# Scaling x tiles in place and turning them plainly, with a new order of work in the first stage of a decoder layer

### What is the reference?

```python
def rms_norm(x, g):
    xf = x.astype(jnp.float32)
    y = xf * lax.rsqrt(jnp.mean(xf * xf, axis=-1, keepdims=True) + EPS)
    return (y * g.astype(jnp.float32)).astype(x.dtype)

def decoder_layer(x, c, h0_re, h0_im, conv_past, p):
    mod = jax.nn.silu(c) @ p['w_ada'] + p['b_ada']          # 6 x 1024 columns
    shift_m, scale_m, gate_m, shift_f, scale_f, gate_f = jnp.split(mod[:, None, :], 6, axis=-1)
    h = rms_norm(x, p['norm1_g']) * (1 + scale_m) + shift_m
    z = h @ p['w_in']
    ...
    y5, h_re, h_im = s5_scan(s5_u, h0_re, h0_im, ...)        # s5_u: first 512 columns of z
    ...                                                      # gMLP branch, gates, projection, ConvFFN, final norm
```

### Which lines change?

The diagonal matrices are gone. VectorE multiplies each x tile in place by its rows' factors (`scale`), and TensorE turns it by a transpose against the identity. The lists of all engines get a new order: `mod(2)` and `mod(3)` come earlier, x tiles 4 to 7 are loaded after the third modulation product instead of the fourth, the `la` copies are mixed with the squares, table 0 is made among the evictions of block 3, the `KC` banks differ, the sample tile is turned into other banks, modulation rows use two weight buffers, two table angles move into the scan loop, and rows, past rows and final rows move within it.

Parts of the diff:

```diff
-B7 = ["states", "row0", "row1", "row2", "row3", "past0", "row4", "past1", "fin0", "row5", "past2", "row6", "past3", "row7", "fin1", "fin2",
+B7 = ["states", "row0", "row1", "row2", "row3", "past0", "row4", "fin0", "row5", "past1", "past2", "row6", "fin1", "past3", "row7", "fin2",
       "fin3", "finp"]
-KC_BANK = [1, 2, 3, 3, 4, 5, 4, 5]
+KC_BANK = [3, 6, 7, 3, 4, 5, 4, 5]
...
+    wrow = [wad[1], at(nc, "w_row", [128, 8, 512], BF16, LA_AT)]
...
-            e.wait_ge(s_mps, 4)
+            e.wait_ge(s_mps, 3)
             for t in range(4, NX):
                 e.dma_start(out=xt[t][:], in_=K.x[t * 128:(t + 1) * 128, :]).then_inc(s_x[t], 16)
...
                     for tt in range(4):
                         t = 4 * b + tt
                         if k == 0:
                             e.wait_ge(s_dg, t + 1)
-                        ins = e.matmul(pb[g % 3][:, tt * 128:(tt + 1) * 128], xt[t % NX][:, k * 128:(k + 1) * 128], dg[t % 4][:], start=True, stop=True)
+                        ins = e.transpose(pb[g % 3][:, tt * 128:(tt + 1) * 128], xt[t % NX][:, k * 128:(k + 1) * 128], ident[:])
...
             la_turn(0)
+            mod(2)
             la_turn(1)
             kc(0)
             kc(1)
-            mod(2)
+            mod(3)
             la_turn(2)
+            turn(0, 0)
             la_turn(3)
+            turn(0, 1)
             kc(2)
-            mod(3)
-            turn(0, 0)
             la_turn(4)
-            turn(0, 1)
...
             y(1, 7)
+            fin_rows(1)
+            past(3)
+            y(2, 0)
+            la(7)
+            y(2, 1)
+            y(2, 2)
+            y(2, 3)
             row(7)
-            fin_rows(1)
-            y(2, 0)
-            y(2, 1)
-            la(7)
-            for j in range(2, 8):
+            for j in range(4, 8):
                 y(2, j)
...
             def block_evict(b, half):
                 for k in range(4 * half, 4 * half + 4):
                     evict(b, k)
-                    if b < 3 and k % 2:
-                        square(4 * (b + 1) + k // 2)
-                    if b == 2 and k == 7:
-                        square(16)
+                    after = (1, 3, 5, 7) if b == 0 else (3, 5, 6, 7)
+                    if b < 3 and k in after:
+                        square(4 * (b + 1) + after.index(k))
+                    if b == 3 and half:
+                        table(0, k - 4)
                 if half and b < 3:
                     root(b + 1, 4)
-                if half and b == 2:
-                    root(4, 1)
...
-            for t in range(4):
-                square(t)
-            root(0, 4)
...
-            for i in range(4):
-                la(i)
+            square(0)
+            square(1)
+            la(0)
+            square(2)
+            square(3)
+            la(1)
+            root(0, 4)
+            la(2)
             block_evict(0, 0)
+            la(3)
+            block_evict(0, 1)
             la(4)
-            block_evict(0, 1)
...
-            def diag(b, m):
+            def scale(b, m):
                 e.wait_ge(s_sd, b + 1)
                 e.reciprocal(ss(4 * b, m), ss(4 * b, m)).then_inc(s_rc, 1)
-                if b:
-                    e.wait_ge(s_tr, 8 * b)
                 e.wait_ge(s_rc, b + 1)
                 for t in range(4 * b, 4 * b + m):
-                    e.tensor_scalar(dg[t % 4][:], ident[:], ss(t), None, ALU.mult).then_inc(s_dg, 1)
+                    e.tensor_scalar(xt[t % NX][:], xt[t % NX][:], ss(t), None, ALU.mult).then_inc(s_dg, 1)
...
             wp_group(0)
             wp_group(1)
+            wp_group(2)
+            modulation()
+            scale(0, 4)
             kc(0)
             kc(1)
-            wp_group(2)
-            modulation()
-            diag(0, 4)
+            wp_group(3)
+            scale(1, 4)
             kc(2)
-            wp_group(3)
             lc_group(0)
-            diag(1, 4)
-            factors()
-            table_angle(0)
-            diag(2, 4)
             lc_group(1)
+            scale(2, 4)
             kc(3)
             states()
-            diag(3, 4)
+            factors()
+            scale(3, 4)
+            scale(4, 1)
+            table_angle(0)
             lc_group(2)
+            sample()
             lc_group(3)
-            diag(4, 1)
-            sample()
-            for qq in range(1, 4):
-                table_angle(qq)
+            table_angle(1)
...
+                if u < 2:
+                    table_angle(u + 2)
```

More of the change, by code:

```diff
@@ L155, in stage_s5 @@
     mk = run(HS_AT)
+    CTr = mk("CTr", [128, 16, 16]); CTi = mk("CTi", [128, 16, 16]); nCTi = mk("nCTi", [128, 16, 16])
+    mk = run(HS_AT + 4352)
     F = mk("F", [128, 2, 16, 16])
-    CTr = mk("CTr", [128, 16, 16]); CTi = mk("CTi", [128, 16, 16]); nCTi = mk("nCTi", [128, 16, 16])
-    dg = [mk("dg%d" % i, [128, 128]) for i in range(4)]
     rows = at(nc, "st_mod_rows", [128, 2048], F32, ROWS_AT)
@@ L228, in stage_s5 @@
     s_x = [K.sem("a_x_slot%d" % i) for i in range(NX)]
-    s_sq, s_sd, s_rc, s_dg = K.sem("a_sumsq"), K.sem("a_std"), K.sem("a_rstd"), K.sem("a_diag")
+    s_sq, s_sd, s_rc, s_dg = K.sem("a_sumsq"), K.sem("a_std"), K.sem("a_rstd"), K.sem("a_scaled")
+    s_trs = K.sem("a_sample_turned")
     s_tr, s_eva, s_smp = K.sem("a_turned"), K.sem("a_hT"), K.sem("a_sample_gained")
     s_ups, s_ua = K.sem("u_psum"), K.sem("u_evict")
-    s_rw, s_ba = K.sem("r_wada_in"), [K.sem("r_bada_slot%d" % i) for i in range(2)]
+    s_rw, s_ba = [K.sem("r_wada_slot%d" % i) for i in range(2)], [K.sem("r_bada_slot%d" % i) for i in range(2)]
     s_mst, s_mrow, s_mo = K.sem("r_step"), K.sem("r_row"), [K.sem("r_out_slot%d" % i) for i in range(2)]
@@ L252, in y_bank, with w_slot, w_count @@
         return j if j < 7 else 0
+    def w_slot(j):
+        return 1 if j in (5, 7) else 0
+    def w_count(j):
+        return (j - 3) // 2 if j in (5, 7) else min(j + 1, 6)
     def mrow_at(j):
-        return mrow_f if j < 3 else mrow[j % 2]
+        return mrow_f if j < 2 else mrow[j % 2]
     def bada_at(j):
-        return bada_f if j < 3 else bada[j % 2]
+        return bada_f if j < 2 else bada[j % 2]
     def u_count(q, b):
@@ L345, in load_w @@
             def load_w(j):
-                if j:
+                if j == 0:
+                    e.wait_ge(s_mps, 4)
+                elif j < 5:
                     e.wait_ge(s_b7, B7_AT["row%d" % (j - 1)])
+                elif j == 5:
+                    e.wait_ge(s_sps, 4)
                 else:
-                    e.wait_ge(s_mps, 4)
+                    e.wait_ge(s_b7, B7_AT["row%d" % (j - 2)])
                 c0 = 2048 + j * 512
-                e.dma_start(out=wad[1][:], in_=cw(K.wada[:, c0:c0 + 512])).then_inc(s_rw, 16)
+                e.dma_start(out=wrow[w_slot(j)][:], in_=cw(K.wada[:, c0:c0 + 512])).then_inc(s_rw[w_slot(j)], 16)
             def load_b(j):
-                if j == 3:
-                    e.wait_ge(s_tr, 34)
+                if j == 2:
+                    e.wait_ge(s_trs, 2)
                 c0 = 2048 + j * 512
@@ L377, in _ @@
             for j in range(8):
-                if j < 7:
+                if j < 4:
                     load_w(j + 1)
+                elif j < 6:
+                    load_w(j + 2)
                 row(j)
@@ L382, in _ @@
                     load_b(j + 1)
+                if j == 3:
+                    load_w(5)
             e.wait_ge(s_tfree, 4)
@@ L437, in turn @@
                         e.wait_ge(s_modT, 2)
-                    elif g < 3:
-                        e.wait_ge(s_kc, g)
-                    else:
+                    elif g >= 3:
                         e.wait_ge(s_eva, g - 2)
@@ L450, in turn_sample @@
                 e.wait_ge(s_dg, 17)
-                e.wait_ge(s_eva, 32)
+                e.wait_ge(s_la, 8)
                 for k in range(8):
-                    ins = e.matmul(pb[k // 4][:, (k % 4) * 128:(k % 4 + 1) * 128], xt[0][:, k * 128:(k + 1) * 128], dg[0][:], start=True, stop=True)
+                    ins = e.transpose(pb[4 + k // 4][:, (k % 4) * 128:(k % 4 + 1) * 128], xt[0][:, k * 128:(k + 1) * 128], ident[:])
                     if k % 4 == 3:
-                        ins.then_inc(s_tr, 1)
+                        ins.then_inc(s_trs, 1)
             def b7_begins(name):
@@ L463, in states_turn @@
                 e.wait_ge(s_st, 64)
-                e.wait_ge(s_CT, 7)
+                e.wait_ge(s_kc, 3)
                 for pr in range(16):
@@ L481, in kc @@
                 sg, jj = tau_place(KC_ORDER[n])
-                if n < 2:
-                    e.wait_ge(s_wp, 2)
-                elif n == 2:
+                e.wait_ge(s_wp, 2 * sg + 2)
+                if n == 0:
                     e.wait_ge(s_wc, 4)
+                elif n < 3:
+                    e.wait_ge(s_CT, 7)
                 elif n == 3:
-                    e.wait_ge(s_kc, 3)
+                    e.wait_ge(s_kc, 1)
                 elif n < 6:
```

(155 more changed lines are left out.)

### What does the profiler show before the change?

How to read it: one execution, slowest core, us unless ns; L and a number is a source line. 1 busy time by engine, 2 the same in 40 slices (tenths; PEclk the granted TensorE clock), 3 DMA queues, 4 the chain that set the end, 5 groups by cost and what they waited for, 6 DMA issues and landing times. The chain is left out here.

```text
span 1127.6 us, 19055 instructions; the slowest of 8 cores (1117.9 to 1127.6 us)
## 1 busy us (share of the span) xinstructions
PE 1034.3 (92%) x6632; PEld 559.0 (50%) x6632; DVE 738.6 (66%) x1193; ACT 519.2 (46%) x741; POOL 295.1 (26%) x270
## 2 busy tenths in 40 slices
PE   4677698887999999999999999999999999998996
PEld 4676464455555544444444444444444555454443
DVE  6664788774666555555699777776226999996222
ACT  5467436563444454454455544443114555552111
POOL 1001212315100301110210455553224543442222
PEclk9989889898999999999999999999999999998999
DMA  9786423579500524561598899985235544630232
GB/s 155 115 216 150 72 37 60 87 129 108 70 1 2 57 38 70 71 127 38 187 295 191 152 131 127 128 103 71 93 118 125 73 54 68 81 43 13 94 112 94
DMA packets 128427, 111.58 MB, mean 99 GB/s; under 512 B 33284, under 2 KB 114980, under 8 KB 128268
## 3 DMA queue, kind: packets, MB, share of 16 engines
q0 software_dynamic: 102576, 52.47, 37.5%
q1 hardware_dynamic: 25756, 57.88, 16.4%
HBM read 142.83 MB, written 19.41 MB: 144 GB/s over the span
## 5 line engine op out<-in xcount | busy, mean ns | idle before, releaser
L1983 PE MATMUL pp<-hT,gy_region 128*128 128x512 bf16 (+1 forms) x1376 | 300.8, 378 | 3.6 <-PEq L1685 1.4
L1983 PEld LDWEIGHTS pp<-hT,gy_region 128*128 128x128 bf16 x1376 | 132.5, 97 | 163.4 <-issue 5.0
L1995 PE MATMUL pp<-wdn,aT 128*128 128x512 bf16 x748 | 162.9, 381 | 0.0
L1894 POOL TENSOR_TENSOR aT<-Cg,Cv 128x1024 bf16<-128x1024 f32 (+1 forms) x44 | 103.4, 2350 | 159.5 <-DVE Cv L2092 97.1
L1995 PEld LDWEIGHTS pp<-wdn,aT 128*128 128x128 bf16 x748 | 73.5, 98 | 88.7 <-issue 1.6
L2046 ACT ACTIVATE junk<-x1t 128x1024 bf16<-128x1024 f32 x17 | 18.0, 1056 | 140.6 <-POOL x1t L1906 140.6
L2019 ACT ACTIVATE Cv<-pp,bcv,wc 128x1024 f32<-128x1024 f32 (+1 forms) x44 | 52.9, 1202 | 63.3 <-PE pp L1983 63.3
L2019 ACT ACTIVATE Cg<-pp,bcv,wc 128x1024 f32<-128x1024 f32 (+1 forms) x44 | 52.8, 1201 | 53.7 <-PE pp L1983 53.6
L1906 POOL TENSOR_TENSOR x1t<-x1t,yt 128x512 f32<-128x512 f32 x34 | 43.0, 1265 | 125.8 <-DVE yt L2135 125.8
L1623 DVE SCALAR_TENSOR_TENSOR tB<-tB,tZ 128x512 f32<-128x512 f32 (+1 forms) x40 | 24.4, 611 | 71.8 <-ACT tZ L1509 71.8
L1441 PE MATMUL pp<-hT,wga 128*128 128x512 bf16 (+1 forms) x320 | 65.4, 347 | 0.0
(11 more groups left out here) (348 smaller groups left out, 1899.3 us busy)
## 6 DMA issues: line engine op xcount, KB each, us to landing
gy_region<-w_up POOLq DMA_DIRECT2D x44, 512.0 KB, 8.1
wad<-w_ada POOLq DMA_DIRECT2D x12, 1024.0 KB, 12.5
xt<-x SPq DMA_DIRECT2D x17, 512.0 KB, 9.1
x1t<-x_scratch SPq DMA_DIRECT2D x17, 512.0 KB, 3.3
y<-x1t SPq DMA_DIRECT2D x17, 512.0 KB, 2.6
wdn<-w_down POOLq DMA_DIRECT2D x8, 704.0 KB, 8.8
xtB<-x SPq DMA_DIRECT2D x9, 512.0 KB, 8.2
x_scratch<-xtB SPq DMA_DIRECT2D x9, 512.0 KB, 7.3
```

The costliest lines, as they stand in the source:

```text
L1894: e.tensor_tensor(aT[:, i, 0:m], Cg[n % 2][:, 0:m], Cv[n % 2][:, 0:m], ALU.mult).then_inc(s_at, 1)
L1983: ins = e.matmul(ps[:, c0:c0 + n_], W[:, k, half, :], h2T[:, k, t0 + c0:t0 + c0 + n_], start=(k == 0), stop=(k == 7))
L1995: ins = e.matmul(ps[:, h * 512:(h + 1) * 512], aT[:, kc, loc:loc + 128], wdn[:, kc, h * 512:(h + 1) * 512], start=(kc == 0), stop=(kc == 21))
```

### What were the times without the change?

| what | value |
|---|---|
| time, median of 3 runs | 1129.76 us (1127.77 to 1130.9) |
| profiled execution, its own time | 1129.12 us |
| span of that execution, slowest core (4) | 1127.6 us |
| spans of the 8 cores | 1117.9 to 1127.6 us |
| busy TensorE / VectorE / ScalarE / GpSimd | 1034.3 / 738.6 / 519.2 / 295.1 us |
| TensorE busy within 120 to 140 us | 9.61 us |
| VectorE busy within 120 to 140 us | 14.18 us |
| first scan matmul of `la(0)` (line 525) | 139.46 us |
| last matmul of the stage (line 684) | 255.15 us |
| first matmul of the next stage (line 1405) | 259.16 us |

### What was predicted before the run?

No engine saturated in the first 255 us; a relay between engines bounds it. Savings of 15 to 25 us, less 7 us scaling and 2 us at the handover, were put at about 14 us less: 1115.5 us, range 1106 to 1127.

### Did it help?

The edit cost 0.64% of the run time.

| | kernel before | changed kernel |
|---|---|---|
| time, median of 5 runs | 1130.9 us (1127.77 to 1133.91) | 1140.22 us (1139.34 to 1141.61) |
| ratio to the kernel before | 1 | 1.0064, 95% interval 1.0042 to 1.0086 |
| spans of the 8 cores in the profile | 1117.9 to 1127.6 us | 1130.6 to 1137.8 us |

A forecast was written before the change was run, and what follows sets the result against it.

The forecast's parts named there:

- mostly absorbed: Scan: two angle tables, about 5 us, return to VectorE's loop, which sat idle 13.9 us, so they cost little.
- The front, 12 to 18 us earlier: First 255 us, relay before the scan: savings less added scaling, so the scan begins 12 to 18 us earlier.
- The three waits that the forecast named: Before the scan: second state-weight turn 4.09 us, block 1's first square 4.25 us, first scan matmuls 6.44 us, counted as saved.
- The further 1 to 3 us for each block: Relay, blocks 1 to 3: VectorE work moved behind the relay's steps shortens each by 1 to 3 us more.
- The scaling, 7 us on the chain that leads to the scan: Relay before the scan: scaling tiles adds some 2 us per block, all four on the relay, 7 us.
- I give back 2 us there: Stage end: last modulation row comes later with the next stage's weights queued behind it, costing 2 us.
- the strongest way to a slower kernel: Weights queued behind the last row land after the scan's end, and scaling eats the front's gain: 1136 us; slower, chance 0.07.
- The sum: Whole kernel: about 14 us less, later stages untouched, giving 1115.5 us; chance of faster 0.85.

### Why was the prediction wrong?

The forecast was 1115.5 us, faster; the kernel came out at 1140.22 us, slower by 0.64%. Two steps failed. The scan grew by 11.3 us, where the forecast had its new work "mostly absorbed", and so the earlier start of the scan was worth nothing. And the handover to the next stage, put at 2 us, cost 7.2 us, which is the main cause of the kernel being slower than before and not merely level. The change puts modulation row 7 later, and GpSimd issues the next stage's weights (two loads of 1 MB) behind its part of that row. The first load was issued 10.8 us ahead of the end of the stage's last matmul instead of 19.4 us, the loads were still in flight when the scan ended, and TensorE stood idle between the stages for 11.0 us instead of 3.7 us (medians of the cores). With nothing but these loads issued ahead of row 7, the changed kernel took 1130.61 us, a ratio of 0.998 to the kernel before instead of 1.0064, with 3.7 us of idleness.

- **The front, 12 to 18 us earlier.** Right in kind, slightly too large. The first scan matmul came at 124.27 us instead of 139.46 us on the slowest cores, but only 11.4 us earlier in the median of the cores. The three waits that the forecast named (4.09, 4.25 and 6.44 us) are at 0.40, 0 and 0.50 us. The range had a slip: 15 to 25 us saved less 7 us of scaling is 8 to 18 us, and 11.4 us lies within that. The further 1 to 3 us for each block were not tried apart.
- **The scaling, 7 us on the chain that leads to the scan.** The price for a block was right (2.74 us for four scaled tiles, 0.87 us for four diagonals), the serial sum was too high: with the diagonals back in the new order, the scan began only 3.0 us earlier.
- **The scan, "mostly absorbed".** This step failed. The forecast set the 4.9 us of the two angle tables against VectorE's idle time as a sum, 13.9 us. That sum was four waits on the slowest core, of 4.79 us ahead of the first scan unit and of 0.85, 2.79 and 5.50 us later, and the tables were put into the first two units, where VectorE had waited 1.8 us in all. It also left out what the moved matrices and rows would do inside the loop. From its first unit to its third VectorE took 39.7 us instead of 25.7 us, with 8.8 us of waits instead of 1.8 us and the 4.9 us of tables. The scan grew from 116.4 to 127.7 us and swallowed all of the front's gain. On the slowest core VectorE waited 5.54 and 2.27 us for kernel matrices now placed behind the second scan product, and TensorE stood idle for 5.14 us ahead of the third one, which then ran at half the clock. Behind it a second limit lay hidden: modulation row 2 had moved into the scan and freed its weight buffer 10 us later, so that with the matrices put back alone TensorE waited 6.57 us for row 3's weights and the scan stayed at 128.2 us. With row 2 moved up alone, and the next stage's weights early, it stayed at 127.2 us. With all three it took 120.4 us and the kernel 1122.27 us, 0.77% faster than the kernel before.
- **The handover, "I give back 2 us there".** The mechanism was seen, and named as the strongest way to a slower kernel; its size was not. It cost 7.2 us of idle time, because the lead of the loads fell from 19.4 to 10.8 us while the second one took 17.1 to 18.5 us to land. In the kernel before, putting that row late alone cut the lead to 12.4 us and cost some 3.5 us (1136.68 us, ratio 1.0031).
- **The sum.** The front gave 11.4 us, the scan took 11.3 us, the handover 7.2 us. About 1 us more came after it, where the next stage took 40.1 instead of 39.0 us up to its first gate item.

The clock has its part in the scan. From 150 to 180 us the granted clock was 0.67 to 0.71 of full speed on the cores of the changed kernel, 0.83 to 0.94 before, and 0.83 to 0.89 with both waits gone. The same 32 matmuls took 2.02 us in a busy stretch (granted clock 1.00, 2.4 GHz) and 3.81 us right behind 5.14 us of idleness (granted clock 0.50, 1.2 GHz). The Trainium skill, in "TensorE: Matmul & The Clock Gate", section "What's actually happening", says that TensorE falls to half its clock after it has idled. By that a wait is paid twice, and the trace agrees. How much of the 11.3 us is the clock's was not taken apart.

Two things are slow in the handover, the loads and the last stores (4.8 to 6.7 us to landing on the eight cores, 1.4 to 1.7 us before). The traces say which one holds it. In the changed kernel the next stage's first matmul follows the second load's landing by 2.6 to 3.2 us on every core, and so it does on every core with row 7 late in the kernel before, with the matrices put back alone and with the diagonals back. Behind the last store's landing it comes 1.9 to 5.2 us later in these kernels. So it is the landing of the loads.

What stays open: the scan of 120.4 us is still longer than the 116.4 us of the kernel before. VectorE's first two units take 32.2 us in it instead of 25.7 us. The two angle tables, 4.9 us, stand in them and were outside the scan before, but no run moved them back.

### What carries over to other kernels?

A gain in front of a relay (a chain of steps handed from engine to engine) is worth only what the next in-order lists let through. An engine's idle time as a sum absorbs nothing: ask where in the list the idle time lies, and whether the added work is put there. For every item that a reordering moves later, ask which engine meets it in program order, which buffer it frees, and which load starts behind it. When undoing one suspect changes nothing, look at what waits right behind it, since two waits in parallel chains must go together. Keep the loads of the next stage off the queue position of work that may slip: their lead on the stage's end has to cover their landing time, on the slowest core too.

### What was not expected of the hardware?

With 2 MB of loads in flight, stores of 8 KB took 4.8 to 6.7 us to land in the changed kernel, where they took 1.4 to 1.7 us in the kernel before. And the same two loads landed after 9.4 and 14.7 us on one core of the kernel before and after 15.3 and 19.8 us on another, so that a lead that just suffices on most cores does not on the slowest, which sets the time of the chip.
